# A decoder layer on eight cores: two of eight weight blocks as one 128-column product, query highs written from PSUM, the third key weights split first

## The chip, the cores and the metric

The kernel runs on the 8 NeuronCores of one Trainium2 chip, without exchange between them: each core computes its own 64 of the 512 tokens. The metric is the device time of the slowest core in microseconds (us), the median of several executions. A core's engines run beside each other and meet only at semaphores: TensorE (PE, matmuls; its weight loads are listed as PEld), VectorE (DVE), ScalarE (ACT), GpSimd (POOL) and SyncE (SP), which issues the transfers.

## The reference

One layer of a decoder, batch 1, 512 tokens, width 1024, all float32:

```python
h = x @ W_in + b_in            # q, k, v of both branches, forget logits, two gates
o_sb = stick_breaking_attention(q_sb, k_sb, v_sb)            # 8 heads of 64
o_fx = forgetting_attention(q_fx, k_fx, v_fx, cumsum(log_sigmoid(f_logit)))   # 8 heads of 64
merged = sigmoid(g_sb) * (o_sb @ w_proj_sb) + sigmoid(g_fx) * (o_fx @ w_proj_fox)
x = layer_norm(alpha * x + merged @ w_out)
u_gate, u_val = split(x @ w_up)                              # 2816 each
a = gelu(causal_dwconv3(u_gate) + b_conv) * u_val
x = layer_norm(alpha * x + a @ w_down)
```

Stick-breaking weights need log_sigmoid of the scores and a reversed cumulative sum along the keys. The forgetting branch is a softmax with a cumulative bias.

## The kernel before

Each core holds 66 token columns (64 and a halo of two for the convolution), laid out with features on the partitions. All weights come as one stream of 123 blocks of 128 x 1024 float32 (0.52 MB), which SP loads in the order of their use into a ring of 20 slots; 8 and 2 more slots join late in the attention. A block is issued once PE has used the block that held its slot, and once the block four before it has arrived.

A float32 matmul costs PE two passes, each a weight load and a matmul. For keys, values and down projections, which have 512 columns to stream, the kernel splits both operands into a high part in a short format (float32r) and the rest: ScalarE copies the high part (`high(n)`, L389 to L395, into one of six slots of `w_hi`), and GpSimd (L379), or VectorE for the down projections (L723), subtracts it. Work on a core's own 66 columns takes the plain weights: `block_product` (L788) makes one 128 x 128 block as two products of 64 weight columns, one for each half of the output partitions.

The order on each engine is written out by hand:

- Values of all tokens first, then the forget logits (N_F), whose ScalarE part is L417 to L425: a copy, and Abs, Exp, Ln. VectorE's part is L557 to L579 (`forget_sums`).
- Eight units u, a pair of heads each, even ones stick-breaking, odd ones forgetting. PE: query job, `keys(u)`, two gate jobs, `turn(u-1)` (transposes of the weights, L923), `score(u)`, `mix(u-1)`. Job j needs job j-2 read (`job_read`).
- VectorE's `read_job("query", u)` (L585 to L595) reads the query from PSUM into `q_t`, casts it four times into `q_high` (both halves of the partitions, two heads), and subtracts for the two lows (`q_low`, L594).
- For a stick-breaking unit ScalarE does Abs, Exp, Ln (L458 to L462), VectorE two reversed scans (L649) and a subtract (L652), ScalarE an Exp (L467); then PE turns.
- ScalarE makes the high part of the first two keys' weights ahead of the forget gates, that of the third (`n_key(2)`) in unit 0 behind Ln (L464), those of the others in pairs at the end of odd units (L478).
- Then projections with gates, w_out, the first LayerNorm, and the channel mixing: 22 steps f of `gate_up(f)`, `values_up(f)` and, from f = 4 to 19, `down(f-4)`. The other six down products come at the end, behind f = 21. `residual()` follows `down(0)`. ScalarE and VectorE make convolution, Gelu, product and splits.

`rows_of(e)` is half e of the partitions, `job_place(j)` the PSUM place of a job.

Of the kernel before, what the change touches and what calls it, by code (L numbers as in the profile page):

```python
# [17 lines left out]
P = 128  # L18
# [3 lines left out]
HEAD_DIM = 64  # L22
# [8 lines left out]
KB = D_MODEL // P  # L31
# [7 lines left out]
NQ = HALO + MAIN  # L39
# [12 lines left out]
def n_key(u):  # L52
    return n_query(u) + 1
# [88 lines left out]
def layer(nc, xT, x_own, x_rows, w_stream, cols, rows, ident_in, masks, out):  # L142
# [90 lines left out]
    with ExitStack() as ctx:  # L233
# [149 lines left out]
        def _(act):  # L383
# [14 lines left out]
            for k in range(KB):  # L398
# [5 lines left out]
                for h, (arrival, ready) in enumerate(((first_in, first_high), (raw_in[0], hi_ready))):  # L404
# [5 lines left out]
            used(act, SPLIT[SPLIT_INDEX[N_F] - HI_SLOTS])  # L410
            nc.scalar.activation(f_columns(w_hi[:, SPLIT_INDEX[N_F] % HI_SLOTS, :], 0), f_columns(raw(N_F), 0),
                                 ACT.Copy).then_inc(hi_ready, 1)
            high(n_key(0))
            high(n_key(1))


            act.wait_ge(const_in, 4 * 16)  # L417
# [30 lines left out]
            for u in range(UNITS):  # L448
                p = u // 2
                if u % 2 == 0:  # L450
                    key_parts(u)
                    if u > 0:
                        turned_copy(u - 1)
                    act.wait_ge(sb_masked, p + 1)

                    if p > 0:
                        act.wait_ge(turned, u - 1)
                    nc.scalar.activation(sb_t[0:NQ], sb_z[0:NQ], ACT.Abs).then_inc(sb_absed, 1)  # L458
                    act.wait_ge(sb_absed, p + 1)
                    nc.scalar.activation(sb_t[0:NQ], sb_t[0:NQ], ACT.Exp, scale=-1.0).then_inc(sb_exped, 1)  # L460
                    act.wait_ge(sb_exped, p + 1)
                    nc.scalar.activation(sb_t[0:NQ], sb_t[0:NQ], ACT.Ln, bias=1.0).then_inc(sb_lned, 1)  # L462
                    if u == 0:
                        high(n_key(2))  # L464
                    key_parts(u + 1)
                    act.wait_ge(sb_logged, p + 1)
                    nc.scalar.activation(sb_t[0:NQ], sb_t[0:NQ], ACT.Exp).then_inc(sb_weighed, 1)  # L467
                    key_sums(u + 1)
                    turned_copy(u)
                else:  # L470

                    for e in range(2):
                        act.wait_ge(fx_maxed, 2 * p + e + 1)
                        nc.scalar.activation(fx_p[0:NQ, e, :], fx_p[0:NQ, e, :], ACT.Exp, bias=fx_nmax[0:NQ, e:e + 1],  # L474
                                             scale=-1.0, accum_out=fx_sum[0:NQ, e:e + 1]).then_inc(fx_exped, 1)
                    for v in (u + 2, u + 3):
                        if v < UNITS:
                            high(n_key(v))  # L478
# [48 lines left out]
        def _(dve):  # L527
# [53 lines left out]
            def read_job(kind, index):  # L581
                j = JOB[kind, index]
                dve.wait_ge(job_done, j + 1)
                if kind == "query":
                    nc.vector.tensor_scalar(q_t[:], job_place(j), col[:, COL_Q + index:COL_Q + index + 1],  # L585
                                            HEAD_DIM ** -0.5, ALU.add, ALU.mult).then_inc(q_whole, 1)
                    dve.wait_ge(q_whole, index + 1)
                    for e in range(2):
                        for place in (rows_of(e), rows_of(1 - e)):
                            nc.vector.tensor_copy(q_high[place, e, :], q_t[rows_of(e), :]).then_inc(q_doubled, 1)  # L590
                    for e in range(2):
                        dve.wait_ge(q_doubled, 4 * index + 2 * e + 1)
                        low = q_low[:, e, :] if index % 2 == 0 else q_low_sel[:, 2 * (index // 2) + e, :]
                        done = nc.vector.tensor_tensor(low[rows_of(e), :], q_t[rows_of(e), :], plain(q_high[rows_of(e), e, :]),  # L594
                                                       ALU.subtract)  # L595
                elif kind == "gate":
                    done = nc.vector.tensor_scalar(gT[:, index, :], job_place(j), col[:, COL_G + index:COL_G + index + 1],
                                                   None, ALU.add)
                else:
                    done = nc.vector.tensor_copy(oT[:, index // 2 + PAIRS * (index % 2), :], job_place(j))  # L600
                done.then_inc(job_read, 1)
# [182 lines left out]
        def _(pe):  # L784
# [201 lines left out]
            for k in range(KB):  # L986
                pe.wait_ge(normed, k // 4 + 1)
                last = nc.tensor.transpose(four(X1_BANK + k // 4)[:, k % 4, :], r_rows[0:NQ, P * k:P * (k + 1)], ident[0:NQ, 0:NQ])
                if k % 4 == 3:
                    last.then_inc(x1_turned, 1)  # L990

            def gate_up(f):
                n = N_UP["gate", f]
                arrived(pe, n)
                if f >= 2:

                    pe.wait_ge(cv_done, f - 1)
                for k in range(KB):
                    if f == 0:
                        pe.wait_ge(x1_ready, k + 1)  # L1000
                    last = block_product(bank(GATE_BANK + f % 2)[:, 0:NQ], raw(n)[:, P * k:P * (k + 1)], x1T[:, k, :], k == 0, k == KB - 1)
                last.then_inc(block_done, 1)

            def values_up(f):
# [3 lines left out]

                    pe.wait_ge(act_ready, f - 1)
                for k in range(KB):  # L1010
                    last = block_product(bank(VAL_BANK + f % 2)[:, 0:MAIN], raw(n)[:, P * k:P * (k + 1)],
                                         x1T[:, k, HALO:NQ], k == 0, k == KB - 1)
                last.then_inc(block_done, 1)

            def down(f, halves=(0, 1)):
# [97 lines left out]
```

## Time and profile before

| | us |
|---|---|
| median of 2 runs (281.21 to 283.81) | 282.51 |
| profiled execution, its own time | 282.5 |
| its spans, slowest and fastest core | 280.7, 273.4 |
| median span of die 0, die 1 | 277.9, 277.5 |
| busy on core 0: PE, PEld | 244.1, 191.9 |
| busy on core 0: DVE, ACT, POOL | 173.1, 111.1, 41.9 |
| DMA moved | 69.34 MB, mean 247 GB/s |

The profile is that of core 0, the slowest. A span runs from a core's first to its last instruction. Line numbers (L649) are those of the kernel before; L786 is the helper through which all matmuls but the transposes go, so PE's work is told apart by its tiles: `own` is the core's own columns, `x1T` the input of the channel mixing, `a_parts` the split activation of the down product. In a group of rows, "64x66" behind a tile is partitions x elements, and "128*64" on PE is contraction rows x weight columns. The granted clock is 1.00 for 2.4 GHz and 0.50 for 1.2 GHz.

### The profile page before, as it was taken

How to read it: one execution, taken by the hardware profiler on the slowest of the kernel's cores; microseconds unless marked ns; L12 is line 12 of the kernel's file. 1: busy time of each engine (PE TensorE's matmuls, PEld its weight loads, DVE VectorE, ACT ScalarE, POOL GpSimd, SP SyncE). 2: the span in 40 equal slices, each digit the busy share in tenths (PEclk: the TensorE clock that was granted, in tenths of full speed). 3: DMA queues.
4: the chain of work that ended last, by engine and by line, in shares of the span. 5: the costliest groups of instructions: out<-in, count | busy, mean ns of one | idle time of the engine just before them, and what ended most of it. 6: DMA issues, size and time to landing. Idle time of an engine off the chain costs nothing.

```text
span 280.7 us, 7571 instructions; the slowest of 8 cores (273.4 to 280.7 us)
## 1 busy us (share of the span) xinstructions
PE 244.1 (87%) x3224; PEld 191.9 (68%) x3225; DVE 173.1 (62%) x353; ACT 111.1 (40%) x173; POOL 41.9 (15%) x21
## 2 busy tenths in 40 slices
PE   6799999999689999999998479987799999998570
PEld 2588888887578877778777363366698788877250
DVE  1439922597879789887785120275357667764845
ACT  3446320044482475453468100034225544544710
POOL 0559943000415006003000000000000000000000
PEclk9999999999979999999999959999799999999777
DMA  6999999999432763736629999999899999999101
GB/s 133 280 348 308 327 341 304 274 313 323 165 150 113 250 204 101 284 107 207 219 85 293 275 316 318 225 347 314 299 310 324 308 326 298 312 319 364 61 2 37
DMA packets 20168, 69.34 MB, mean 247 GB/s; under 512 B 2273, under 2 KB 2529, under 8 KB 20135
## 3 DMA queue, kind: packets, MB, share of 16 engines
q1 hardware_dynamic: 20135, 68.86, 77.1%
q8 instruction: 26, 0.43, 0.7%
q14 instruction: 7, 0.06, 0.1%
HBM read 68.58 MB, written 0.26 MB: 245 GB/s over the span
## 4 chain that ended last, share of the span: by engine, by line
PE 62%; DVE 13%; DMA 9%; ACT 8%; issue 6%; SPq 0%; DVEq 0%; ACTq 0%
PE ps L786 60%; DMA ring<-w_stream_in 9%; PE ps L923 2%; DVE q_high L590 2%; DVE sb_t L649 2%; ACT sb_t L467 2%; ACT k_parts L439 1%; ACT w_hi L395 1%; ACT fx_p L474 1%; DVE ring_lo L723 1%; DVE k_parts L618 1%; DVE fx_p L658 0%; DVE r_parts L694 0%; DVE bn_parts L764 0%; DVE fx_p L638 0%
## 5 line engine op out<-in xcount | busy, mean ns | idle before, releaser
L379 POOL TENSOR_TENSOR ring_lo<-ring,w_hi 128x1024 fp32r<-128x1024 f32 x16 | 40.4, 2540 | 90.4 <-ACT w_hi L395 81.8
L395 ACT ACTIVATE w_hi<-ring 128x1024 fp32r<-128x1024 f32 x29 | 30.2, 1049 | 15.8 <-DMA ring<-w_stream_in 15.8
L786 PEld LDWEIGHTS ps<-x1T,ring 128*64 128x64 f32 x896 | 28.4, 137 | 6.7 <-issue 6.6
L786 PE MATMUL ps<-x1T,ring 128*64 128x66 f32 (+1 forms) x896 | 30.6, 224 | 1.9 <-DVE a_raw L731 1.2
L786 PE MATMUL ps<-x_hi,w_hi 128*128 128x512 f32 x72 | 29.0, 402 | 0.0
L786 PE MATMUL ps<-x_lo,w_hi 128*128 128x512 f32 x72 | 28.1, 391 | 0.0
L786 PEld LDWEIGHTS ps<-own,ring 128*64 128x64 f32 x768 | 24.8, 141 | 4.4 <-issue 4.4
L786 PE MATMUL ps<-own,ring 128*64 128x66 f32 x768 | 26.8, 227 | 0.9 <-DVE q_low L594 0.9
L531 DVE TENSOR_TENSOR x_lo<-x_raw,x_hi 128x512 fp32r<-128x512 f32 x8 | 16.9, 2147 | 14.4 <-ACT x_hi L400 14.4
L786 PE MATMUL ps<-x_hi,ring_lo 128*128 128x512 f32 x64 | 24.9, 390 | 0.0
L786 PE MATMUL ps<-w_hi,a_parts 128*128 128x512 f32 x44 | 20.8, 474 | 4.1 <-DVE ring_x_lo L723 2.9
L723 DVE TENSOR_TENSOR ring_lo<-ring,w_hi 128x1024 fp32r<-128x1024 f32 x14 | 17.2, 1226 | 11.2 <-ACT w_hi L395 11.2
L439 ACT ACTIVATE k_parts<-ps,col 64x512 fp32r<-64x512 f32 x16 | 10.9, 682 | 24.4 <-PE ps L786 24.2
L748 DVE SCALAR_TENSOR_TENSOR conv<-ps,col,conv 128x64 f32<-128x64 f32 x44 | 12.5, 284 | 12.9 <-ACT conv L496 11.7
L786 PE MATMUL ps<-w_hi,x_hi 128*128 128x512 f32 x64 | 17.3, 393 | 2.9 <-ACT w_hi L407 2.9
L786 PE MATMUL ps<-x1T,ring_x 128*64 128x66 f32 (+1 forms) x448 | 16.1, 236 | 3.9 <-issue 3.8
L496 ACT ACTIVATE conv<-ps,col 128x64 f32<-128x64 f32 x22 | 8.8, 402 | 26.1 <-PE ps L786 26.1
L786 PEld LDWEIGHTS ps<-x1T,ring_x 128*64 128x64 f32 x448 | 15.3, 150 | 5.2 <-issue 5.2
L786 PE MATMUL ps<-ring_lo,x_hi 128*128 128x512 f32 x64 | 16.9, 389 | 0.0
L786 PE MATMUL ps<-w_hi,x_lo 128*128 128x512 f32 x64 | 16.9, 389 | 0.0
L590 DVE CAST q_high<-q_t 64x66 fp32r<-64x66 f32 x32 | 16.2, 507 | 1.0
L786 PEld LDWEIGHTS ps<-w_hi,x_hi 128*128 128x128 f32 x64 | 11.9, 188 | 6.2 <-ACT w_hi L407 2.6
(122 smaller groups left out, 375.0 us busy)
## 6 DMA issues: line engine op xcount, KB each, us to landing
ring<-w_stream_in SPq DMA_DIRECT2D x98, 512.0 KB, 6.6
ring_x<-w_stream_in SPq DMA_DIRECT2D x20, 512.0 KB, 6.8
x_raw<-xT_in SPq DMA_DIRECT2D x8, 256.0 KB, 11.1
ring_h<-w_stream_in SPq DMA_DIRECT2D x4, 512.0 KB, 6.4
ring<-w_stream_in SPq DMA_DIRECT2D x2, 256.0 KB, 5.2
vb_row<-rows_in SPq DMA_DIRECT2D x1, 512.0 KB, 10.6
ln_rows<-rows_in SPq DMA_DIRECT2D x2, 256.0 KB, 9.1
own<-x_own_in SPq DMA_DIRECT2D x1, 264.0 KB, 14.5
```

The costliest lines, as they stand in the source:

```text
L379: nc.gpsimd.tensor_tensor(low(n), raw(n), plain(w_hi[:, j % HI_SLOTS, :]), ALU.subtract).then_inc(lo_ready, 1)
L395: nc.scalar.activation(w_hi[:, j % HI_SLOTS, :], raw(n), ACT.Copy).then_inc(hi_ready, 1)
L439: nc.scalar.activation(k_parts[own_rows, e, :], bank((u + 1) % 2)[own_rows, :], ACT.Identity, bias=col[own_rows, COL_K + u:COL_K + u + 1]) ...
L467: nc.scalar.activation(sb_t[0:NQ], sb_t[0:NQ], ACT.Exp).then_inc(sb_weighed, 1)
L496: nc.scalar.activation(conv[:, f % 2, :], bank(GATE_BANK + f % 2)[:, HALO:NQ], ACT.Identity, bias=col[:, COL_CB + f:COL_CB + f + 1], scale ...
L531: nc.vector.tensor_tensor(x_lo[:, k, :], x_raw[:, k, :], plain(x_hi[:, k, :]), ALU.subtract).then_inc(xlo_ready, 1)
L590: nc.vector.tensor_copy(q_high[place, e, :], q_t[rows_of(e), :]).then_inc(q_doubled, 1)
L649: nc.vector.tensor_tensor_scan(part, part, sb_r[0:NQ, e, :][:, ::-1], 0.0, ALU.add, ALU.add).then_inc(sb_summed, 1)
L723: nc.vector.tensor_tensor(low(n), raw(n), plain(w_hi[:, SPLIT_INDEX[n] % HI_SLOTS, :]), ALU.subtract).then_inc(down_lo_ready, 1)
L748: nc.vector.scalar_tensor_tensor(conv[:, j, :], bank(GATE_BANK + j)[:, tap:tap + MAIN], col[:, c:c + 1], conv[:, j, :], ALU.mult, ALU.add) ...
L786: return nc.tensor.matmul(out_, lhs, rhs, start=start, stop=stop, skip_group_check=True)
L923: last = nc.tensor.transpose(bank(TURN_BANK + e)[:, NQ * r:NQ * (r + 1)], weights[0:NQ, e, P * r:P * (r + 1)], ident[0:NQ, 0:NQ])
```

## The change

Three places are edited.

1. In the channel mixing, blocks 3 and 7 of the eight in every gate and value product go through `product` with all 128 weight columns, in place of `block_product` with two times 64.
2. The four query highs are computed from PSUM by the same two-operation instruction that writes `q_t`, each on 64 partitions, and no longer cast from `q_t`. The wait for `q_t` now stands behind them, ahead of the lows.
3. ScalarE makes the high part of `n_key(2)` ahead of the forget gates. GpSimd works through the splits in the same order as before and follows.

```diff
-            high(n_key(0))
-            high(n_key(1))
+            for u in range(3):
+                high(n_key(u))
...
                     nc.scalar.activation(sb_t[0:NQ], sb_t[0:NQ], ACT.Ln, bias=1.0).then_inc(sb_lned, 1)
-                    if u == 0:
-                        high(n_key(2))
                     key_parts(u + 1)
...
                                             HEAD_DIM ** -0.5, ALU.add, ALU.mult).then_inc(q_whole, 1)
-                    dve.wait_ge(q_whole, index + 1)
                     for e in range(2):
                         for place in (rows_of(e), rows_of(1 - e)):
-                            nc.vector.tensor_copy(q_high[place, e, :], q_t[rows_of(e), :]).then_inc(q_doubled, 1)
+                            nc.vector.tensor_scalar(q_high[place, e, :], job_place(j, rows_of(e)),
+                                                    col[rows_of(e), COL_Q + index:COL_Q + index + 1], HEAD_DIM ** -0.5,
+                                                    ALU.add, ALU.mult).then_inc(q_doubled, 1)
+                    dve.wait_ge(q_whole, index + 1)
...
+            def wide_or_tiled(k):
+                return product if k % 4 == 3 else block_product
+
...
-                    last = block_product(bank(GATE_BANK + f % 2)[:, 0:NQ], raw(n)[:, P * k:P * (k + 1)], x1T[:, k, :], k == 0, k == KB - 1)
+                    last = wide_or_tiled(k)(bank(GATE_BANK + f % 2)[:, 0:NQ], raw(n)[:, P * k:P * (k + 1)], x1T[:, k, :], k == 0, k == KB - 1)
...
-                    last = block_product(bank(VAL_BANK + f % 2)[:, 0:MAIN], raw(n)[:, P * k:P * (k + 1)],
-                                         x1T[:, k, HALO:NQ], k == 0, k == KB - 1)
+                    last = wide_or_tiled(k)(bank(VAL_BANK + f % 2)[:, 0:MAIN], raw(n)[:, P * k:P * (k + 1)],
+                                            x1T[:, k, HALO:NQ], k == 0, k == KB - 1)
```

## Rows read from the trace of the kernel before

**Rows 1.** List of cores: span, mean granted TensorE clock.
```profile
core 0: 280.7 us, clock 0.957
...
core 1: 273.4 us, clock 0.970
```

**Rows 2.** Busy time by stage: length, PE, PEld, DVE, ACT, POOL, PEclk, DMA share, GB/s.
```profile
198.00:235.00 37.00, 35.98 (x725) 30.73 (x727) 22.37 (x60) 16.09 (x30) 0.00 (x0) 0.95 0.98 314
```

**Rows 3.** PE's waits, core 0 and then core 1: total us, times, longest.
```profile
PE ps L786 <- issue: 10.6, 4, 5.5
...
PE ps L786 <- issue: 4.3, 5, 1.6
```

**Rows 4.** Chain that ended last: start us, us, what.
```profile
71.05 4.49 DVE sb_t L649 x2
...
78.03 0.68 PE ps L923 x8
...
194.50 3.79 issue
```

**Rows 5.** Timeline of ScalarE: start us, us, instruction, idle before and its releaser.
```profile
55.65 0.59 ACT L419 ACTIVATE f_low<-ps 64x512 f32<-64x512 f32 x1 [13.22 <-PE ps L786]
```

**Rows 6.** Timeline of GpSimd.
```profile
71.56 2.89 POOL L379 TENSOR_TENSOR ring_lo<-ring,w_hi 128x1024 fp32r<-128x1024 f32 x1 [26.65 <-ACT w_hi L395]
...
106.75 4.74 POOL L379 TENSOR_TENSOR ring_lo<-ring,w_hi 128x1024 fp32r<-128x1024 f32 x2 [18.74 <-ACT w_hi L395]
```

**Rows 7.** Timeline of VectorE.
```profile
13.35 2.44 DVE L531 TENSOR_TENSOR x_lo<-x_raw,x_hi 128x512 fp32r<-128x512 f32 x1 [1.35 <-ACT x_hi L400]
19.31 0.69 DVE L531 TENSOR_TENSOR x_lo<-x_raw,x_hi 128x512 fp32r<-128x512 f32 x1 [3.53 <-ACT x_hi L400]
...
57.40 0.27 DVE L585 TENSOR_SCALAR q_t<-ps,col 128x66 f32<-128x66 f32 x1
57.71 0.86 DVE L590 CAST q_high<-q_t 64x66 fp32r<-64x66 f32 x4
...
96.58 2.34 DVE L649 TENSOR_TENSOR_SCAN sb_t<-sb_t,sb_r 66x512 f32<-66x512 f32 x2 [1.07 <-ACT sb_t L462]
...
107.06 4.93 DVE L590 CAST q_high<-q_t 64x66 fp32r<-64x66 f32 x4
```

**Rows 8.** Busy time by stage, other stretches, columns as in the second group.
```profile
186.70:272.30 85.60, 75.82 (x1512) 63.79 (x1512) 52.67 (x140) 37.16 (x68) 0.00 (x0) 0.94 0.85 274
...
78.00:90.40 12.40, 12.38 (x149) 10.13 (x149) 10.35 (x21) 6.20 (x11) 4.76 (x2) 0.86 0.25 96
101.80:113.70 11.90, 10.99 (x148) 8.92 (x148) 10.01 (x20) 6.19 (x11) 4.74 (x2) 1.00 0.57 191
198.60:202.00 3.40, 3.40 (x72) 3.40 (x68) 0.69 (x3) 0.49 (x2) 0.00 (x0) 0.50 0.85 306
263.50:270.30 6.80, 5.68 (x13) 4.06 (x14) 4.37 (x7) 3.27 (x4) 0.00 (x0) 0.50 0.01 2
```

**Rows 9.** Timeline of PE, fifth unit.
```profile
112.62 1.16 PE L786 MATMUL ps<-own,ring 128*64 128x66 f32 x32 [0.91 <-DVE q_low L594]
```

**Rows 10.** Timeline of PE, one gate and one value product together.
```profile
208.30 2.09 PE L786 MATMUL ps<-x1T,ring 128*64 128x66 f32 x64
```

**Rows 11.** Timeline of PE and its weight loads around one down product.
```profile
210.31 0.19 PEld L786 LDWEIGHTS ps<-w_hi,a_parts 128*128 128x128 f32 x1
210.32 0.50 PE L786 MATMUL ps<-w_hi,a_parts 128*128 128x512 f32 x1
210.42 0.19 PEld L786 LDWEIGHTS ps<-ring_lo,a_parts 128*128 128x128 f32 x1
...
211.12 0.40 PE L786 MATMUL ps<-ring_lo,a_parts 128*128 128x512 f32 x1
211.44 0.14 PEld L786 LDWEIGHTS ps<-x1T,ring 128*64 128x64 f32 x2 [0.37 <-issue]
```

**Rows 12.** Timeline of the weight loads, first residual product behind the first down product.
```profile
203.41 0.30 PEld L786 LDWEIGHTS ps<-alpha_i,x1T 128*64 128x64 f32 x3 [0.37 <-issue]
```

## The prediction

> **What bounds the kernel now.** I read the list of cores first: spans run from 273.4 us (core 1) to 280.7 (core 0), so what sets the time is the worst core [rows 1]. The profiled execution took 282.5 us, its longest span 280.7, so 1.8 us lie around it; the two timed runs have their median at 282.5 as well, so a sum made against this execution needs no correction.
>
> Then the busy time by stage [rows 2]. TensorE (PE) is busy 36.0 of the 37 us from 198 to 235, in the channel-mixing stage, and there the 16 DMA engines are also at 0.98, moving 314 GB/s. So that stage has two limits close together: PE's own work, and the stream of weights. Taken from the first product with x1T (186.7) to PE's last (272.3) it lasts 85.6 us, of which PE is busy 75.8 [rows 8]. The rest, 9.8 us, is what PE waits for weights, for splits, and for nothing that the profile names: PE's waits marked "issue" come to 10.6 us on core 0 and 4.3 on core 1 [rows 3], and that difference of 6.3 is nearly the whole 7.3 us between their spans. Two of core 0's are 5.5 us before the gated merge and 3.8 us in the channel-mixing stage, at 194.5 [rows 4].
>
> Last the chain that ended last [rows 4], where the attention begins: scores, ScalarE's Abs, Exp, Ln, VectorE's two scans, subtract, Exp, turns. PE's matmuls ahead of the turns end at 74.8; it stands idle for 3.2 us until 78.03. The loads run in step with the attention here, since a slot of the ring is reloaded only when PE has used it: in one stretch of the attention, 101.8 to 113.7, PE is busy 11.0 of 11.9 us and the DMA share is 0.57 [rows 8]. Time won in the attention therefore starts everything after it earlier too, weights included.
>
> **Third key weights first.** Nothing is removed; ScalarE's high copy of n_key(2) goes from behind the first Ln to before the forget gates, and with it GpSimd's subtract. ScalarE begins the forget gates at 55.65, after 13.2 us of idling [rows 5], so its copy of n_key(1) ended at 42.4; it takes 1.0 and waited for block 14, which thus came at 41.4. Block 18 is four blocks of 0.52 MB later; at the 314 GB/s that the DMA engines reach that is 6.7 us, so it is there at about 48; copy (1.0) and subtract (2.4) end by 52, under PE's value products, with 4 us to spare. Its slot of w_hi was last held by value block 5, used before then. No DMA moves.
>
> What it frees: GpSimd's subtract started at 71.56 [rows 6], inside the two scans of L649, which took 4.48 us; the same pair with GpSimd idle took 2.34 [rows 7]. The first scan takes 1.22 us in both cases, so it is the second that stands still. The scans are on the chain, and everything after them in it follows at once; PE has its next products done at 74.8. Gain 2.1 us, PE's wait falls from 3.2 to 1.1. Behind that wait the granted clock fell: in the stretch from the turn at 78.03 to the next its mean is 0.86 and PE is busy 12.4 us; the same work at clock 1.00 took 11.0 [rows 8]. Behind the wait of 0.9 us at 111.7 [rows 9] it stayed whole, behind the one of 3.8 us at 194.5 it was half. So I take another 1.4 us. If the drop stays, this is 0.
>
> **Query highs from PSUM.** Per unit four casts from q_t (0.86 us, 0.22 each) become four two-operation instructions on PSUM. The nearest row is q_t itself, the same instruction on all partitions: 0.27 [rows 7]. Bounds for four: 0.86, as the casts, and 1.2, at 0.3 each with what lies between; I take 1.2, the row that has the same source. At units 2 and 4 the four casts take 4.9 us, beside GpSimd's pair of subtracts (106.75 to 111.49) [rows 6, 7]. Highs from PSUM should pass there. But the two lows (L594) still read two tiles of SBUF, and that kind waits for GpSimd as well: x_lo, 0.69 us with GpSimd idle, took 2.44 beside it [rows 7]. So the second low is late next, done at about 111.7 (GpSimd's end and its own 0.2) instead of 112.5. At unit 4 PE waits 0.9 us for exactly this (the gate job needs job_read) [rows 9]: gain 0.7 (0.9, all of the wait, if the lows pass). At unit 2 the keys' ScalarE copy ends at the same time anyway: 0. At unit 0 the casts run from 57.71, the lows behind them, and then the forget sums (L567), whose input from ScalarE comes in that same moment: no cover, so 0.3 us lost (0 to 0.4), with forget sums, key parts and first score queued behind it. Elsewhere the queries lie under ScalarE's Abs, Exp and Ln. Sum: gain 0.4.
>
> Attention in all: 2.1 + 1.4 + 0.4 = **3.9 us earlier**.
>
> **The wide blocks.** 22 gates and 22 values have two of eight blocks wide: 88 blocks. A tiled block is two 64-column products, each two passes: four loads and four matmuls. 64 matmuls take 2.09 us from the first's start to the last's end, which itself takes 0.22: 1.87 for 32 pairs, 0.06 a pair, 0.12 a block [rows 10]. A wide block has two loads and two matmuls.
>
> No row has a 128-column f32 load with 66 moving columns. From the side of the load: two loads of 128 columns in a row start 0.11 apart (210.31, 210.42 [rows 11]), and the second does so while the first matmul runs. Per load that is 0.11, so a wide block is 0.22: 0.10 more than tiled. The other end is the turns, 128 columns wide and 66 moving, eight in 0.68 us less some 0.2 for the last: 0.06 a matmul [rows 4]. But a turn is another kind of instruction, and plain loads grow with their columns: 0.14 for 64 of them, 0.19 for 128 [rows 11], 0.05 for 64 more. I take 0.11.
>
> Then the change of shape. The last tiled matmul before a down product starts at 208.30 + 2.09 - 0.22 = 210.17; the next load starts at 210.31, 0.15 later, instead of 0.06, and no matmul overlaps it. The other way, the last down matmul starts at 211.12, streams 0.21 (512 columns at 2.4 GHz), and the next tiled load comes at 211.44, 0.11 after the stream; the first tiled matmul comes 0.05 behind its load, which it had nothing to overlap with [rows 11]. That this isn't a semaphore: the residual products follow the down product with no wait in the code, and the loads' idle time ahead of their first is the same 0.37 us (203.41 [rows 12], 211.44 [rows 11]). For 66 columns this gives 0.15 again.
>
> An isolated wide block, counted from the start of the last tiled matmul: load +0.15, second load +0.26, second matmul +0.37, next tiled load +0.52, its matmul +0.57. Tiled it would be +0.18. So each costs **0.39 us**. Block 3 of each product is isolated (44), block 7 of each gate too (22), and block 7 of the six values that no down product follows: 72. In the 16 others a down product follows, which changes shape anyway: there +0.48 stands against +0.38, 0.10. Sum 72 x 0.39 + 16 x 0.10 = **29.7 us** of PE time, 1.3 on top of the 3.14 that a gate, a value and a down take now (208.30 to 211.44).
>
> What lies beside it: of the 9.8 us that PE idles now nearly all goes, as PE comes later than its weights (DMA share 0.98 until late [rows 2]); I keep 1.0 (a rest of issue waits, and the last splits). That gives back 8.8. Half the clock fell on 3.40 and 5.68 us of busy time behind such waits [rows 8]; at full clock that is 4.5 less. PE's instructions fall by 352 in this stage, and over more time, so its issue waits shrink. The ring is full at the stage's start; the last load is issued near 257 and PE would be past 270, so slots released late cost nothing more. VectorE and ScalarE have shorter work per f than PE. Stage: 29.7 - 8.8 - 4.5 = **16.4 us longer**, PE the bound from end to end, on every core.
>
> **Sum.** 282.5 - 3.9 + 16.4 = **295.0 us**.
>
> **A rule that speaks for more.** By the rows a load overlaps a matmul in flight across the whole array (210.42, with the first down matmul running since 210.32 [rows 11]). The Trainium skill, TensorE: Matmul & The Clock Gate, Part 3 (The mechanism), says that a load overlaps matmuls in flight only when its row group differs. By that the second load of a wide block would wait for the first matmul; the trace contradicts it for the down products, and it stays as the second rival.
>
> **The rivals.**
> - *Changes of shape are free, and PE's slack swallows the rest.* Then 88 x 0.10 = 8.8 us is less than the 9.8 of idle, the end stays with the last weights, and these come 3.9 us earlier: 278.6; with the issue waits (4 us in this stage) gone too, 275. It is faster by over 2% only if over 1.8 us of those go. Against it: the gaps in [rows 11, 12]. It decides if an isolated block costs under 0.2 us. Chance 0.10, 0.04 of it faster.
> - *No overlap of load and matmul in a wide block*: 0.055 (66 columns twice at 2.4 GHz) more for each, 4.8 in all: 299.8. Against it [rows 11]. Chance 0.09.
> - *Wide loads at the turns' pace*: an isolated block costs 0.29, 72 x 0.29 = 20.9 for the stage, 8.8 less than forecast: 286.2. For it that turns are 128 x 66 too; against it how plain loads grow with their columns. Chance 0.13, by the bound of 2% mostly "same".
> - *The clock falls in the channel mixing*, as PE pauses at each change. At half clock tiled matmuls come 3.40 / 72 = 0.047 apart against 0.03 [rows 8, 10], 1.6 times; a quarter of the stage's 102 us so is 15 us: 310. Against it: each pause is under 0.2 us. Chance 0.05.
> - *Forecast*: 0.63, alone 291 to 299.
>
> The range from 286 to 300 leaves out the first and the fourth. About 2% (5.6 us) is what a measurement of this kernel can tell from no change: slower means above 288.2. Slower: 0.63 + 0.09 + 0.05 + 0.03 of the third; faster 0.04, rounded to 0.05; the rest same.
>
> **What would show it.** Right: the scans at 71 take 2.3 us, PE's wait behind them 1.1, clock 1.00 around 80; the casts' 4.9 us become about 1.2, with a low of over 2 us behind them; PE starts the channel mixing near 183 and f to f takes 4.4 us instead of 3.14; gaps of 0.15 around each wide block; DMA share clearly under 0.98 late in the stage; PE the end. Wrong: f to f of 3.4 or less, or the chain still ending in DMA waits from 235 on.

## The result, and the profile after

| | before | after |
|---|---|---|
| median, us | 283.0 (10 executions) | 305.5 (11 executions) |
| ratio, 95% interval | | 1.0745 [1.0661, 1.0829] |
| profiled execution, its own time | 282.5 | 300.6 |
| spans, slowest and fastest core | 280.7, 273.4 | 298.8, 286.9 |
| attention, first scores to last mix | 90.1 to 91.5 | 85.3 on all eight |
| channel mixing, first x1T product to PE's last | 84.5 to 87.9 | 101.5 to 103.0 on seven cores, 116.1 on core 2 |

The kernel became 7.5% slower. The forecast was 295.0 (286 to 300): the direction is right, the size isn't. One plain remark for all that follows: in many executions of the experiments, of the kernel before too, pairs of cores stood at a granted clock of 0.81 for long stretches; the times of such cores are left out below, and where most executions had them no median is compared. "The mixing" is the channel mixing throughout, and a core "at 0.50" has its clock at half.

First the list of cores of the kernel after (span, mean granted clock). Seven stand within 3.5 us of each other, one is 8 us behind them:

```profile
core 0: 286.9 us, clock 0.993
core 1: 287.0 us, clock 0.987
core 2: 298.8 us, clock 0.937
...
core 4: 290.4 us, clock 0.976
```

In each of the 13 executions on record at least one core (1 to 6 of 8) had a mean clock of 0.93 to 0.94 and a span of 298 to 305 us, while the others needed 284 to 292: 38 of 104 cores in all. The slowest core sets the time, so this happens every time, though not to the same core. The profiled execution is the shortest of the 13; in the others the slowest core had a span of 299 to 305 us. Of those no trace was kept, so the 5 us between this profile and the median are not taken apart here.

The page of the profile (core 2) in 40 slices of 7.5 us; digits are tenths:

```profile
PE   8999999989999999999879989999999999999780
...
PEclk9999999999999999999999975556999999999977
DMA  6999999998674674675999999999999998000001
```

PE is full from slice 25 on, but its clock is half in slices 25 to 27 and in parts of 24 and 28. Late in the stage DMA falls to 0 long before PE ends (slice 35 on): the stage no longer ends with the last weights. The same by stage on core 2 (stretch, its length, busy us and instructions of PE, PEld, DVE, ACT, POOL, then clock, DMA share, GB/s):

```profile
173.90:195.00 21.10, 21.10 (x214) 17.70 (x216) 5.01 (x24) 2.88 (x9) 0.00 (x0) 0.54 0.95 310
195.00:201.90 6.90, 6.90 (x70) 5.82 (x69) 2.71 (x8) 2.32 (x4) 0.00 (x0) 0.50 1.00 322
201.90:206.40 4.50, 4.50 (x18) 3.66 (x18) 0.95 (x1) 0.00 (x0) 0.00 (x0) 0.50 0.99 305
206.40:215.00 8.60, 8.60 (x124) 7.14 (x123) 3.47 (x11) 2.77 (x6) 0.00 (x0) 1.00 0.95 302
```

and on core 0, which kept its clock:

```profile
76.00:86.00 10.00, 10.00 (x145) 8.49 (x144) 8.89 (x19) 4.79 (x8) 4.74 (x2) 1.00 0.49 157
...
176.40:194.50 18.10, 18.10 (x284) 15.21 (x284) 7.51 (x31) 5.21 (x12) 0.00 (x0) 1.00 0.99 309
...
176.40:278.10 101.70, 99.61 (x1336) 79.69 (x1336) 52.53 (x139) 37.29 (x68) 0.00 (x0) 1.00 0.76 243
198.00:235.00 37.00, 37.00 (x506) 29.29 (x508) 19.36 (x51) 13.30 (x25) 0.00 (x0) 1.00 1.00 315
```

On core 2 the clock is 0.50 from 175.7 to 206.4. That is steps 0 to 4, in which no down product runs, and the first down product with part of the residual: the down product starts at 201.96, and the clock is back 4.4 us later. PE is busy without a gap all the while. The 280 matmuls of steps 0 to 4 take core 2 from 173.86 to 201.96, 28.1 us, of which 1.8 at full clock; core 0 does them from 176.37 to 193.62, in 17.3 us (the 284 in its row of 18.1 us are these and the first four of the down product). From 198 to 235 it has 37.00 us of work in 37 where the kernel before had 35.98 [rows 2]: PE alone is the limit there now.

Where did core 2 lose its clock? The timeline of PE at the LayerNorm, core 2:

```profile
172.84 0.92 PE L988 MATMUL ps<-ident,r_rows 66*128 66x66 f32 x8 [0.84 <-DVE r_rows L710]
173.86 4.79 PE L786 MATMUL ps<-x1T,ring 128*64 128x66 f32 x56
```

and core 0, with two later steps and the turns of the first unit:

```profile
63.74 0.68 PE L786 MATMUL ps<-k_parts,q_high 128*66 128x512 f32 x2 [0.82 <-DVE k_parts L618]
...
74.27 0.68 PE L923 MATMUL ps<-ident,sb_t 66*128 66x66 f32 x8 [0.68 <-ACT sb_t L465]
...
83.04 2.29 PE L786 MATMUL ps<-own,ring 128*64 128x66 f32 x64
...
175.36 0.92 PE L988 MATMUL ps<-ident,r_rows 66*128 66x66 f32 x8 [0.83 <-DVE r_rows L710]
176.37 3.59 PE L786 MATMUL ps<-x1T,ring 128*64 128x66 f32 x56
...
205.38 3.53 PE L786 MATMUL ps<-x1T,ring 128*64 128x66 f32 x56
...
209.83 3.53 PE L786 MATMUL ps<-x1T,ring 128*64 128x66 f32 x56
```

Both waited 0.83 to 0.84 us for the LayerNorm. The other six cores had the same wait, of 0.82 to 0.84 us. On core 2 the clock fell 1.8 us after the first product of the mixing, on the seven others it didn't. Step to step core 0 takes 209.83 - 205.38 = 4.45 us, against 3.14 before. A wide block's two loads, in the timeline of PEld on core 0, start 0.30 - 0.19 = 0.11 us apart (one takes 0.19):

```profile
176.93 0.30 PEld L786 LDWEIGHTS ps<-x1T,ring 128*128 128x128 f32 x2
```

The waits of PE on core 0 (total, times, longest) hold one issue wait in place of four [rows 3], none of it in the channel mixing:

```profile
PE ps L786 <- issue: 3.0, 1, 3.0
...
PE ps L786 <- DVE ring_x_lo L723: 2.1, 2, 1.1
```

In the attention, VectorE on core 2 answers to [rows 7] and GpSimd to [rows 6]:

```profile
68.61 2.34 DVE L649 TENSOR_TENSOR_SCAN sb_t<-sb_t,sb_r 66x512 f32<-66x512 f32 x2 [0.82 <-ACT sb_t L462]
...
78.59 1.23 DVE L587 TENSOR_SCALAR q_high<-ps,col 64x66 fp32r<-64x66 f32 x4
79.85 3.37 DVE L594 TENSOR_TENSOR q_low<-q_t,q_high 64x66 fp32r<-64x66 f32 x2
```

```profile
49.57 2.41 POOL L379 TENSOR_TENSOR ring_lo<-ring,w_hi 128x1024 fp32r<-128x1024 f32 x1 [3.45 <-ACT w_hi L395]
78.39 4.74 POOL L379 TENSOR_TENSOR ring_lo<-ring,w_hi 128x1024 fp32r<-128x1024 f32 x2 [26.42 <-ACT w_hi L395]
```

The scans take 2.34 us instead of 4.48 now that the third split is done at 52; the highs pass GpSimd, and a low of some 3.1 us stands behind them.

**Where the time went.** Core 0, before to after: 280.7, less 1.2 up to the first scores, less 4.8 in the attention (90.1 to 85.3), less 4.4 from the last mix to the mixing (31.7 to 27.3), plus 16.5 in the mixing (85.2 to 101.7): 286.8, measured 286.9. Core 2 starts the mixing 2.5 us earlier than core 0 and needs 14.4 more: 298.8. Of the 14.4, 12.9 lie ahead of the second down product, where the clock was half; the other 1.5 go with a second stretch at 0.50, 3.4 us from 284.9 on, which cores 1 and 4 have too (mixing 103.0 in place of 101.5).

### The profile page after: what moved, and what is told of

Read it like the earlier page. It is cut to its first block, busy times and chain, and to the rows that moved or that the text cites. A ratio compares the mean times of both kernels' runs of the same rounds, so it can differ in the third digit from the quotient of the medians.

```text
span 298.8 us, 7228 instructions; the slowest of 8 cores (286.9 to 298.8 us)
## 1 busy us (share of the span) xinstructions
PE 279.7 (94%) x3049; PEld 216.5 (72%) x3049; DVE 170.3 (57%) x353; ACT 111.2 (37%) x173; POOL 41.5 (14%) x21
## 4 chain that ended last, share of the span: by engine, by line
PE 82%; DVE 9%; ACT 5%; issue 2%; DVEq 0%; ACTq 0%
PE ps L786 80%; PE ps L923 2%; ACT sb_t L465 1%; ACT k_parts L439 1%; DVE sb_t L649 1%; ACT fx_p L472 1%; DVE k_parts L618 1%; DVE r_parts L694 0%; DVE bn_parts L764 0%; DVE k_sums L576 0%; DVE y L762 0%; DVE r_rows L691 0%; DVE sb_t L652 0%; DVE sb_z L627 0%; DVE f_low L568 0%
## 5 line engine op out<-in xcount | busy, mean ns | idle before, releaser
L786 PE MATMUL ps<-x1T,ring 128*64 128x64 f32 (+3 forms) x784 | 50.9, 244 | 0.1
L786 PEld LDWEIGHTS ps<-x1T,ring 128*64 128x64 f32 (+1 forms) x784 | 42.1, 147 | 11.5 <-issue 4.6
L748 DVE SCALAR_TENSOR_TENSOR conv<-ps,col,conv 128x64 f32<-128x64 f32 x44 | 12.5, 284 | 46.2 <-ACT conv L494 45.5
L786 PE MATMUL ps<-x1T,ring_x 128*64 128x66 f32 (+1 forms) x392 | 34.2, 298 | 0.0
L786 PEld LDWEIGHTS ps<-x1T,ring_x 128*64 128x64 f32 x392 | 28.4, 195 | 6.4 <-issue 1.1
L786 PE MATMUL ps<-x_lo,w_hi 128*128 128x512 f32 x72 | 28.1, 391 | 0.0
L786 PEld LDWEIGHTS ps<-own,ring 128*64 128x64 f32 x768 | 24.0, 137 | 3.6 <-issue 3.4
L786 PE MATMUL ps<-own,ring 128*64 128x66 f32 x768 | 26.1, 223 | 0.0
L529 DVE TENSOR_TENSOR x_lo<-x_raw,x_hi 128x512 fp32r<-128x512 f32 x8 | 15.2, 1914 | 16.9 <-ACT x_hi L400 16.9
L786 PE MATMUL ps<-w_hi,x_hi 128*128 128x512 f32 x64 | 17.1, 392 | 0.2
L786 PEld LDWEIGHTS ps<-x_hi,w_hi 128*128 128x128 f32 x72 | 13.5, 188 | 3.2
L786 PEld LDWEIGHTS ps<-x_lo,w_hi 128*128 128x128 f32 x72 | 13.5, 188 | 2.6
```

The lines of the kernel that those rows point to most:

```text
L529: nc.vector.tensor_tensor(x_lo[:, k, :], x_raw[:, k, :], plain(x_hi[:, k, :]), ALU.subtract).then_inc(xlo_ready, 1)
L748: nc.vector.scalar_tensor_tensor(conv[:, j, :], bank(GATE_BANK + j)[:, tap:tap + MAIN], col[:, c:c + 1], conv[:, j, :], ALU.mult, ALU.add) ...
L786: return nc.tensor.matmul(out_, lhs, rhs, start=start, stop=stop, skip_group_check=True)
```

## The experiments

Theory after the result: each wide block costs what was forecast, and on top of that a core whose clock falls around the LayerNorm doesn't get it back in steps 0 to 4. Rivals: the pauses at the changes of shape halve it; it is a matter of time; it has to do with the other two edits.

**Each of the small edits alone.** The kernel before with the key edit only:

```diff
-            high(n_key(0))
-            high(n_key(1))
+            for u in range(3):
+                high(n_key(u))
...
-                    if u == 0:
-                        high(n_key(2))
```

> The kernel before with only the third key's weights split ahead of the forget gates. Theory: the pair of scans in unit 0 takes 2.3 us in place of 4.5, PE's wait ahead of the first turns falls from 3.2 to about 0.7 to 1.1, no half clock behind it; the wait of 0.9 us in unit 4 stays. From PE's first scores to its last mix of the attention 3.5 to 4.0 us less than the 90.1 of the kernel before. Rival (the casts beside GpSimd hold the first turns back too): under 3 us.

280.4 us against 283.6, ratio 0.992 [0.988, 0.997]; attention 87.5 us on all cores. PE and then VectorE on core 3:

```profile
73.76 0.69 PE L921 MATMUL ps<-ident,sb_t 66*128 66x66 f32 x8 [1.11 <-ACT sb_t L465]
...
84.56 1.16 PE L784 MATMUL ps<-own,ring 128*64 128x66 f32 x32 [0.84 <-DVE q_low L592]
```

```profile
68.93 2.34 DVE L647 TENSOR_TENSOR_SCAN sb_t<-sb_t,sb_r 66x512 f32<-66x512 f32 x2 [1.50 <-ACT sb_t L462]
...
79.00 4.93 DVE L588 CAST q_high<-q_t 64x66 fp32r<-64x66 f32 x4
```

The wait of 1.1 us and the whole clock behind it are here, as forecast. But PE now waits 0.84 us for the lows at unit 2 too. Before the change six cores, core 0 among them, didn't wait there, since their clock had been half and they were late themselves; cores 1 and 4 waited 0.58 and 0.47. So the attention is 2.6 us shorter than the 90.1 of core 0, not the expected 3.5 to 4.0: a miss, by this one wait. (Against 90.8, the median core of the kernel before, it is 3.3.)

The query edit only:

```diff
-                            nc.vector.tensor_copy(q_high[place, e, :], q_t[rows_of(e), :]).then_inc(q_doubled, 1)
+                            nc.vector.tensor_scalar(q_high[place, e, :], job_place(j, rows_of(e)),
...
```

> The kernel before with only the query highs written from PSUM. Theory: highs 1.23 us a unit in place of 0.86, or of 4.9 beside GpSimd; the second low waits there instead and ends with GpSimd; the wait of 0.9 us in unit 4 goes, 0.3 us are lost in unit 0: the attention 0.6 to 1.4 us shorter. Scans in unit 0 stay at 4.5 us. Rival (the lows wait as long as the casts did): 0.3 us longer.

280.8 us against 283.6, ratio 0.995 [0.989, 1.002]: not told from no change. Attention 87.4 to 90.2, mostly 88.8: 1.3 under core 0's 90.1, within the expected 0.6 to 1.4, and 2.0 under the median core. PE and VectorE on core 3:

```profile
75.47 0.94 PE L925 MATMUL ps<-ident,sb_t 66*128 66x66 f32 x8 [2.79 <-ACT sb_t L467]
```

```profile
68.51 4.47 DVE L651 TENSOR_TENSOR_SCAN sb_t<-sb_t,sb_r 66x512 f32<-66x512 f32 x2 [0.82 <-ACT sb_t L462]
```

So from 90.8 (median core before) the key edit takes 3.3 us, the query edit on top of it 2.2.

**Both small edits, no wide block:**

```diff
             def wide_or_tiled(k):
-                return product if k % 4 == 3 else block_product
+                return block_product
```

> The changed kernel with all blocks of gate and value products tiled again (64 weight columns twice); the early third split and the query highs from PSUM stay. Theory (wide blocks cost PE time at each change of shape, and keep a halved clock from coming back until the first down product): no core shows about 30 us at half clock; the channel mixing takes 85 us from its first product to PE's end, as before the change; the attention is 4.5 us shorter than before; time 277 to 279, ratio to before about 0.98. Rival (the halved clock comes from the pause at the first LayerNorm alone, whatever the shape): one core or more still stands at half clock through the five steps without a down product, +8 us on it, time 283 or more.

> The same kernel as the first tiled one (gate and value products tiled, the other two edits kept), beside the kernel before on another occasion, since in the first comparison cores of both kernels had a granted clock of 0.81 for most of the values and the attention. Theory (a stuck half clock and the changes of shape are the whole loss): 277 to 279 us where the kernel before takes 282 to 283, ratio 0.98; no core at 0.50 for longer than 7 us in the channel mixing. Rival (the two other edits bring nothing): ratio 1.00.

> The third key weights and the query highs only, all blocks of the channel mixing tiled. Two executions of it so far took 276.0 and 274.4, others fell together with a clock of 0.81 on several cores. Theory: attention 4.8 to 6 us shorter, mixing 81 to 86, so 276 to 279 where the kernel before takes 281 to 284: ratio 0.97 to 0.985. Rival (the attention's gain is given back by waits for weights, the mixing being bound by them): ratio 0.99 to 1.00.

In the first two most executions of both kernels had cores at 0.81 (medians 291.9 where the kernel before had 292.9, and 290.2 where it had 291.9). The two with the least of it, no core's mean clock under 0.92, took 276.0 and 274.4. The third can be compared: **277.7 against 282.0 us, ratio 0.985 [0.981, 0.989]**, as expected. Attention 85.3 on most cores, mixing 84 to 90. This version beats both kernels; over the kernel before it gains 1.5%, less than the 2% that the prediction counts as a change, with an interval that leaves out 1. In none of the three profiles was a core at 0.50 for more than 3.4 us at a time in the first 60 us of the mixing; behind them, near the end of the stage, one was for 13.7 us.

**The wide blocks alone** (the first part of the diff in the change, in the kernel before):

> The kernel before with only the wide blocks. Theory: at full clock 102 us from the first product of the channel mixing to PE's end in place of 85; some cores 30 us at 0.50 from its start, there 116; attention as before; slowest core 305 to 310. Rival (the half clock at the LayerNorm comes of the attention being earlier): no core is stuck, 293 to 298.

312.2 us against 283.6, ratio 1.111 [1.101, 1.122], where 305 to 310 was expected; each of the three executions had cores at 0.81, and so this median says little about the half clock. In the profile: mixing 101.7 on core 4, at full clock; 115.9 to 116.0 on cores 2, 3 and 5, each at 0.50 for 30.7 us from its start. The other four stood at 0.81. So the half clock needs neither of the other edits.

**Wide blocks from step 5 on only:**

```diff
-                return product if k % 4 == 3 else block_product
+                return product if k % 4 == 3 and f >= 5 else block_product
```

> The changed kernel with wide blocks only from step f = 5 on; the steps 0 to 4, in which no down product has begun, are tiled. Theory: no core stays at half clock for longer than 7 us; the first five steps take 2.0 us each, the later ones 4.45; the channel mixing is 7.5 us shorter than the 102 us of the changed kernel's cores at full clock, 94.5 plus up to 2 of waits; time 280 to 284. Rival (the clock halves where wide blocks are, at any place): some core is at half clock for 15 us or more in the later steps, time over 290.

> The changed kernel with wide blocks only from step 5 on, once more for cores at full clock. Theory: no core over 7 us at 0.50 in the channel mixing; the steps 0 to 4 take 2.0 us each plus one down product, the later ones 4.45; 94.5 us plus up to 2 of waits from the first product to PE's end. Rival (wide blocks lower the clock wherever they are): 15 us or more at 0.50.

In the first every execution had cores at 0.81 (median 312.5). In the second (median 304.0) cores 2 and 3 have mixings of 95.5 and 97.3, near the expected 94.5 to 96.5, and no core of either profile is at 0.50 for more than 3.4 us at a time in the first 60 us; the one execution without cores at 0.81 took 291.0. The 280 to 284 expected for the whole kernel was too low.

**Wide blocks in steps 0 to 4 only** (the same edit with f < 5):

> Wide blocks in steps 0 to 4 only, tiled from step 5 on. Theory: cores whose clock is whole after the LayerNorm need 4.45 us a step up to the first down product and 3.14 to 3.5 behind it, then wait for weights again as before the change: mixing 84 to 90. A core whose clock was halved there stays at 0.50 until the first down product, about 30 us, and needs 12 to 15 us more. Rival (the half clock comes from the wide blocks all along the stage and not from its first steps): no stretch of 30 us on any core of this kernel.

289.0 us (three executions). In the profile six cores have mixings of 84.8 to 88.7, like tiled ones; cores 4 and 6 have 99.0 and 98.4. Core 4 by stage:

```profile
180.10:210.80 30.70, 30.70 (x268) 25.54 (x269) 7.50 (x24) 5.20 (x12) 0.00 (x0) 0.50 1.00 317
211.00:260.00 49.00, 46.55 (x995) 38.81 (x995) 32.86 (x84) 22.52 (x42) 0.00 (x0) 1.00 0.91 284
```

At full clock the wide blocks of these five steps cost nothing that shows, as PE still waits behind them (on core 0 five waits marked issue, 6.0 us in all). The 11 us over the tiled kernel (277.7) come with the cores at half clock.

**Is it the change of shape?** Only blocks 6 and 7 wide, so that one pair of changes serves two blocks, and all blocks wide, with no change inside a product:

```diff
-                return product if k % 4 == 3 else block_product
+                return product if k >= KB - 2 else block_product
```

```diff
-                return product if k % 4 == 3 else block_product
+                return product
```

> The changed kernel with the two wide blocks of each product side by side (blocks 6 and 7), so the same 88 wide blocks with one change of shape and back per product in place of two. Theory (0.39 us per isolated block, of it 0.10 the wider loads): 0.49 us per pair where it was 0.78, and 0.20 in place of 0.49 ahead of a down product; a step with a down product takes 3.85 us in place of 4.45 at full clock. Rival (the width of the loads costs, not the change of shape): 4.45 stays. The five first steps can still stand at half clock on some cores.

> The changed kernel with all eight blocks of every gate and value product wide: four times the wide blocks and no change of shape left but around the residual products. Theory (0.22 us for a wide block, load bound; the cost of the change lies in the change): a step with a down product takes 16 x 0.22 + 0.93 = 4.45 us at full clock, as much as with two of eight wide. Rival (each wide block costs 0.39 more, wherever it stands): 9.4 us. On the clock: if pauses at changes of shape keep it from coming back, no core is stuck at half here; if sparse streaming does (66 columns twice beside loads of twice 128), all eight may be.

Most executions of both had cores at 0.81 (medians 299.0 and 325.8), so only the profiles are used. Adjacent: a step takes 3.87 us on core 4, where 3.85 was expected, and the mixing 91.0 at full clock, 10.5 less than after, with as many wide blocks. All wide: a step takes 4.50 (expected 4.45), the mixing 103.4 on core 4, at full clock. So the prices of the prediction, 0.22 us for a wide block and the rest for the change of shape, hold for two other arrangements.

On the clock: all wide, cores 1, 2 and 6 stood at 0.50 for 34.1 us, core 5 for 37.5:

```profile
178.80:216.20 37.40, 37.40 (x172) 36.56 (x172) 7.82 (x26) 5.22 (x12) 0.00 (x0) 0.50 0.91 300
```

Adjacent, two cores fell, for 13.7 and 6.8 us, and came back ahead of their first down product. Core 1, whose first down product starts at 198.38:

```profile
179.60:193.30 13.70, 13.70 (x159) 12.50 (x160) 2.81 (x12) 1.99 (x6) 0.00 (x0) 0.50 0.94 302
193.30:198.30 5.00, 5.00 (x99) 4.52 (x96) 2.78 (x9) 2.01 (x4) 0.00 (x0) 1.00 0.99 322
```

So the changes of shape carry most of the cost at full clock, and a half clock stays without any of them too: they are not needed for it. But the same number of wide blocks with half the changes let the clock back sooner, on the two cores seen. Whether the changes add to the half clock is not shown, and it does not always last until a down product.

**What halves the clock, and what gives it back?** The kernel after with no filling products in the LayerNorm, the tiled one in the same way, and the kernel after with more of them:

```diff
-START_FILL, NORM_FILL, FILL_BANK = 10, 15, 0
+START_FILL, NORM_FILL, FILL_BANK = 10, 0, 0
```

```diff
-START_FILL, NORM_FILL, FILL_BANK = 10, 15, 0
+START_FILL, NORM_FILL, FILL_BANK = 10, 19, 0
```

> The changed kernel without the 15 filler products that PE runs under the first LayerNorm, so that PE idles some 4 us there. Theory (a pause of PE at the first LayerNorm makes the clock drop, and the wide blocks keep it down until the first down product): all eight cores stand at 0.50 for about 30 us through the steps 0 to 4; the fastest core is then no better than the slowest of the changed kernel, 300 to 306 us, and cores agree within 6 us. Rival (the drop has nothing to do with the pause): the number of cores with 30 us of half clock stays at 1 to 5 of 8, the others at 287.

> The tiled kernel, again without the filler products under the first LayerNorm. Theory (tiled products bring the clock back by themselves, so the wide blocks are what holds it down): every core drops to 0.50 at the start of the channel mixing and is back at 1.00 in 3.4 to 7 us, before the first down product; cost against the tiled kernel 2 to 4 us in the channel mixing, partly hidden under waits for weights. Rival (only a down product brings the clock back): 20 us or more at 0.50.

> The changed kernel with 19 filler products in place of 15, so that PE is busy until the LayerNorm's result is there (now it idles 0.84 us, then waits between transposes). Theory (pause first, then wide blocks): no core is stuck at half clock, time 288 to 291 on all executions. Rival (the wide blocks let the clock fall by themselves, pause or not): some core of eight still stands at 0.50 for 30 us, 300 to 306.

Without them PE idles 4.07 us at the LayerNorm in place of 0.83. Wide: all eight cores at 0.50 for 30.7 to 34.1 us from the start of the mixing. The three executions took 320 to 323 us, each with cores at 0.81; the others had spans of 297.1 to 304.7. Core 3, whose mixing lasted 114.2 us, by stage:

```profile
174.10:204.90 30.80, 30.80 (x284) 25.52 (x284) 8.66 (x31) 5.20 (x12) 0.00 (x0) 0.50 0.99 327
205.00:215.00 10.00, 10.00 (x135) 8.42 (x135) 3.47 (x11) 2.79 (x6) 0.00 (x0) 1.00 0.80 229
```

Tiled: every core falls to 0.50 in the same place and is back after 3.4 or 6.8 us, still with no down product. Core 3:

```profile
171.30:178.10 6.80, 5.26 (x84) 5.10 (x86) 3.65 (x15) 2.09 (x4) 0.00 (x0) 0.50 1.03 386
178.20:205.00 26.80, 24.25 (x586) 21.58 (x584) 16.10 (x46) 11.14 (x23) 0.00 (x0) 1.00 0.97 312
```

That kernel took 276.9 us, no more than the tiled one with its filling products (277.7, on another chip), where 2 to 4 us more had been expected in the mixing. So a wait of 4 us at the LayerNorm is enough to bring the fall, and the tiled steps undo it. With 19 filling products and wide blocks PE has no wait ahead of the turns, no core of the profile falls to 0.50 in the mixing, and it lasts 101.5 to 103.1 on all eight. Core 0:

```profile
176.00:206.00 30.00, 30.00 (x443) 24.88 (x444) 12.74 (x39) 8.83 (x19) 0.00 (x0) 1.00 0.99 321
```

Its six executions took 304 to 321 us all the same, where 288 to 291 was expected, each with cores at 0.81. The 26 cores without it had mean clocks of 0.976 to 0.994 and spans of 284.5 to 291.4, none like the 38 of 104 of the kernel after; that would leave about 291 to 293 us, an estimate. This repair has no execution without cores at 0.81, and would not beat the kernel before.

With the 15 products as they were, and the wait of 0.83 us, the profiles differ in how often the clock falls within 2 us of the mixing's start: with tiled first steps on 2 of 64 cores (3.4 us each), with wide blocks in them on 12 of 40 (the kernel after, the wide blocks alone, in steps 0 to 4, adjacent, all; cores at 0.81 counted). So the wide blocks don't only keep a lost clock down; behind the same wait more cores lose it. With wide blocks it is none of 8 cores without a wait, 12 of 40 behind 0.83 us, and 8 of 8 behind 4.07.

**Time, or what PE does?** No filling products in the LayerNorm, but twelve of them behind the value product of step 1:

```diff
                 if kind == "down" and f == 0:
                     residual()
+                if kind == "val" and f == 1:
+                    keep_clock(12, 7)
```

> The changed kernel without the 15 filling products of the LayerNorm (as in the run without them, where all eight cores stood at 0.50 for 30.7 to 34.1 us from the start of the channel mixing), but with 12 filling products of 512 columns put behind the value product of step 1. Theory (what brings the clock back is dense streaming, not time): every core's granted clock is 0.50 from the start of the mixing until these products, some 9 to 13 us on, and 1.00 from there; mixing 102 + about 6 (13 us at half clock in place of 30) + 4 for the products themselves = 110 to 113 us, against 114 to 117.5 without them. Rival (it comes back after a fixed time, or only with the down products): still 30 to 34 us at 0.50, mixing 118 or more.

On every core the half clock ends after 13.7 or 17.1 us instead of 30.7 or 34.1; mixing 111.3 to 112.0 instead of 114.2 to 117.5, the twelve products included. Core 3:

```profile
177.10:190.80 13.70, 13.67 (x117) 10.61 (x118) 2.93 (x14) 1.32 (x4) 0.00 (x0) 0.50 0.98 328
190.80:200.00 9.20, 9.20 (x133) 6.98 (x132) 2.24 (x10) 2.24 (x5) 0.00 (x0) 1.00 1.01 307
```

As expected. It moved with the 512-column products put in, so it isn't time. Why a step of tiled products gives the clock back and one with wide blocks among them doesn't, though PE is busy throughout in the latter, no run here tells.

## Why the prediction was right, and where it failed

- **Third key weights**: right in mechanism. Scans 4.48 to 2.34 us, the split over at 52.0, clock 1.00 from 76 to 86. Forecast 3.5 us; alone it brought 3.3 against the median core, and 2.6 against core 0, on which the sum was made, since a wait for the lows at unit 2 came up in its place.
- **Query highs**: the durations were right (1.23 us for four; a low waits for GpSimd next; PE waits 0.82 us ahead of the first score, where core 0 waited 0.56 before the change: 0.26 lost), the term was mis-sized: 0.7 less 0.3 forecast; 2.2 in the attention, on top of the key edit, less 0.26 ahead of it measured. Two parts were missed. "At unit 2 ... 0" held only for the slow clock there; with the key edit PE stands 0.84 us, and that goes. And the first scan starts 0.4 us earlier. With unit 4 (0.84 to 0.91) that is 2.1.
- **Wide blocks**: right, 4.45 us a step against 3.14 + 1.3, with the loads 0.11 apart. The rivals of free changes, of no overlap and of loads at the turns' pace are out: by the prediction's own prices they would have given steps of about 3.5, 4.7 and 4.0 us. The Trainium skill, TensorE: Matmul & The Clock Gate, Part 3 (The mechanism), has a load overlap a matmul in flight only when its row group differs. In the wide blocks the second load starts 0.11 us behind the first, inside the first wide matmul as the profile draws it (0.33 us, with a modelled end). That row is weaker against the rule than the down product's [rows 11], since 66 columns stream in an estimated 0.03 us at 2.4 GHz.
- **Idle given back**: nearly right; 2.1 us of 101.7 stay idle where 1.0 was kept, both waits of the last down products for their splits.
- **The stage at full clock**: forecast 102.0, measured 101.5 to 101.7 on five cores. **The sum for such a core** was too high rather than too low: 295.0 is a span of 293.2, measured 286.9 to 290.4. That the forecast lies only 10 us off the median is partly luck: this error hid a part of the other one. Missing in it were the first scores (1.2 us earlier on core 0), 0.9 more in the attention, and 4.4 between last mix and mixing: the issue wait of 5.5 us ahead of the merge [rows 3, 4] was left standing in the sum, and shrank to 3.0.
- **The step that failed** is the clock in the stage's sum: "at full clock that is 4.5 less", "on every core". It held on most cores and not on the slowest, which stood at 0.50 for 30.7 us and so needed 116.1 us where 102.0 was forecast. The fall stood only in the fourth rival, "the clock falls in the channel mixing, as PE pauses at each change", with a chance of 0.05 and "against it: each pause is under 0.2 us". Its price came near (15 us; measured 14.4, of which 12.9 belong to this fall), by luck in part, as no row stood behind its quarter of the stage; its likelihood and its cause were wrong. The pauses at the changes of shape are not needed for it (all wide). It takes the wait at the LayerNorm, which the kernel before has too, and wide blocks behind it, which then leave the clock at 0.50, in this kernel until the first down product. I took from [rows 8] what a half clock costs while it lasts, where it lasted 3.4 us, and never asked what ends it. One core of eight sets the time, so falls on 38 of 104 cores become a fall in each of 13 executions. Without it the profiled execution would have been core 4's: 290.4 + 1.8 = 292.2, a ratio of 1.03 (an estimate). Why the clock falls more often, and stays down, with wide blocks behind the wait is open.

## What to carry over

Price what a changed stage does to a lost clock, not only to a kept one: behind the same wait the clock stood at half for 3.4 to 6.8 us with tiled products and for 31 to 37 us with two separate wide blocks of eight or all eight wide, and one such stretch of 30.7 us cost 12.5 to 12.9 us of time. On eight cores, judge by the worst core of each execution; an accident that hits a core now and then hits the kernel always. And one wide block among tiled ones pays for two changes of shape, 0.39 us here, of which the block itself is 0.10.

## What the runs showed of the hardware that was not expected

- The same 284 matmuls took 18.1 us at a granted clock of 1.00 (kernel after, core 0) and 30.8 at 0.50 (without filling products, core 3), 1.7 times, with PE shown as busy all the time in both.
- Behind the same wait of 0.83 to 0.84 us at the LayerNorm the clock fell on one core and not on another; without filling products it fell on all eight. What picks the core is open.
- A third level, 0.81, came on pairs of cores (0 and 1, 2 and 3, and so on), often for some 160 us from 13 us on, and again in the mixing, in every kernel on three of the chips. A core at it needed 95.0 us for the attention that otherwise takes 85.3. The Trainium skill, TensorE: Matmul & The Clock Gate, Part 1, names a level of 13/16 that a peak-current limiter sets for a whole die; the level agrees, but here single pairs of a die had it while others stood at 1.00.
- VectorE's first scan waits for ScalarE's Ln, which ends at 68.4 in both single-edit kernels (start 67.36 and 67.34, 1.06 each). With the query edit the scan starts at 68.51, without it at 68.93. What holds it for those 0.4 us is not shown.
